# Decay rows sent through memory, an earlier gather turn and a reordered start in a hybrid mLSTM and mixture-of-experts step

### What is the reference?

```python
def mlstm_chunk_step(carry, inp):
    C, n, m = carry
    q, k, v, gi, lf = inp
    b = jnp.cumsum(lf, axis=-1)
    log_d = jnp.where(causal, b[..., :, None] - b[..., None, :] + gi[..., None, :], -jnp.inf)
    log_inter = b + m[..., None]
    m_t = jnp.maximum(log_inter, jnp.max(log_d, axis=-1))
    d = jnp.exp(log_d - m_t[..., None])
    inter = jnp.exp(log_inter - m_t)
    s = jnp.einsum('bhtd,bhsd->bhts', q, k) * d
    num = inter[..., None] * jnp.einsum('bhtd,bhdv->bhtv', q, C) + jnp.einsum('bhts,bhsv->bhtv', s, v)
    den = inter * jnp.einsum('bhtd,bhd->bht', q, n) + jnp.sum(s, axis=-1)
    h = num / jnp.maximum(jnp.abs(den), jnp.exp(-m_t))[..., None]
    ...
    n_new = decay[..., None] * n + jnp.einsum('bhs,bhsd->bhd', w_s, k)

# after the mixer: x = x + mix @ w_out, RMSNorm, router (top-1 group, top-2 experts in it), then
for e in range(N_EXPERTS):
    hid = jax.nn.silu(x @ w_gate[e]) * (x @ w_up[e])
    y = y + gates[..., e:e + 1] * (hid @ w_down[e])
```

### What was edited?

The decay rows A4 of a tile are written to a small tensor in HBM (ab_d) and read back into dexp, repeated over the partitions, by the SyncE stream; ScalarE takes the exponential in place. The matmuls with sel and sel itself are gone. In the first rounds TensorE's order is other: the transposes of x for tile 2 come ahead of the mix of tile 0, the values of tile 2 in two halves around its sums, and some q columns around the router. In the expert stage the gathered rows of block j + 1 are turned, into a tile of their own (xgS), before the products of block j, and only the scaling waits for block j's gate and up matmuls; the gather of the block after waits for the turn. The normaliser states are transposed by TensorE, copied to 4 partitions and stored from there as rows of 512 bytes. The final norm's weights go to another place.

```diff
@@ -75,6 +75,7 @@
 
     ids_d = nc.dram_tensor("ids_d", [TABLE, 1], I32).ap()
     h2_d = nc.dram_tensor("h2_d", [TOK, D], F32).ap()
+    ab_d = nc.dram_tensor("ab_d", [2, H, P], F32).ap()
     x1_d = nc.dram_tensor("x1_d", [TOK, D], F32).ap()
     YROWS = -(-(YBASE[NE] + (NB - NE) * BLOCK) // P) * P
 
...
@@ -190,6 +190,10 @@
         idraw = win[:, off:off + NP].bitcast(I32)
         off += NP
         idt = win[:, off:off + NP].bitcast(I32)
+        off += NP
+
+        xgS = win[:, off:off + KD * NP * 32].rearrange("p (k a i) -> p k a i", k=KD, a=NP)
+        assert off + KD * NP * 32 <= 15 * D
 
 
 
...
@@ -197,7 +201,7 @@
         ya = [win[:, (15 + i) * D:(16 + i) * D] for i in range(RING)]
         yb = [win[:, t * D:(t + 1) * D] for t in range(NT)]
         scrap = win[:, 10 * D:11 * D]
-        nfg = win[:, 14 * D:15 * D]
+        nfg = wout[:, 6, :]
 
         SOONER = list(range(NT - 4, NT)) + list(range(NT - 4))
         GROUPS = (range(0, 3), range(3, 6), range(6, NT))
...
@@ -341,9 +345,22 @@
                                  "a (k p) d -> p (a k) d", p=P)[:, half * FH:(half + 1) * FH, :]
                              ).then_inc(w_loaded[4 + half], 16)
 
+            def spread_a(t):
+
+                R = ROWS[t]
+                after(sp, "scan_ready", t + 1)
+                sp.dma_start(ab_d[t % 2, :, 0:R], A4[:, 0:R]).then_inc(S["ab_out"], 16)
+                after(sp, "ab_out", 16 * (t + 1))
+                after(sp, "num_done", t)
+                sp.dma_start(dexp[0:R, :, 0:R], ab_d[t % 2, :, 0:R].unsqueeze(0).broadcast_to([R, H, R])
+                             ).then_inc(S["ab_in"], 16)
+
             FILL = 4
+            spread_a(0)
             for t in range(NT):
                 R = ROWS[t]
+                if t + 1 < NT:
+                    spread_a(t + 1)
                 if t < FILL:
 
                     yz = ye_d[t * YROWS // FILL:(t + 1) * YROWS // FILL, :].rearrange("r (a b) -> (r a) b", b=P)
@@ -371,10 +388,10 @@
             for c in range(NP):
                 sp.wait_ge(first[c], 16)
             after(sp, "state_ready", NT)
+            after(sp, "nT_out", 1)
             for st, Co, no in ((Cp, C_prompt, n_prompt), (Cs, C_sample, n_sample)):
                 sp.dma_start(Co[0, 0].rearrange("h d v -> d h v"), st[:, :, 0:DH]).then_inc(S["stores"], 16)
-                sp.dma_start(no[0, 0:1].rearrange("a h d -> d h a"), st[:, :, DH:V1],
-                             allow_slow_non_contiguous=True).then_inc(S["stores"], 16)
+                sp.dma_start(no[0, 0], gt[:, 0 if st is Cp else 1, :]).then_inc(S["stores"], 16)
             sp.dma_start(m_prompt[0, 0:1].rearrange("a h -> h a"), mfin[:, (NT - 2) % 2:(NT - 2) % 2 + 1], allow_slow_non_contiguous=True).then_inc(S["stores"], 16)
             sp.dma_start(m_sample[0, 0:1].rearrange("a h -> h a"), mfin[:, 2:3], allow_slow_non_contiguous=True).then_inc(S["stores"], 16)
             after(sp, "ul_out", 1)
...
@@ -542,7 +556,7 @@
                 load_ids(row)
                 pool.wait_ge(ids_in, 16 * j)
 
-                pool.wait_ge(gx_ready, NP + j - 2)
+                pool.wait_ge(xt_raw, NP + j - 2)
                 add_quarter()
                 pool.wait_ge(carried, 2 * j - 2)
                 carry_wait()
@@ -620,11 +634,10 @@
 
             def decay_matrix(t):
                 R = ROWS[t]
-                after(act, "abc_done", t + 1)
+                after(act, "ab_in", 16 * (t + 1))
                 after(act, "hmt_ready", t + 1)
-                after(act, "num_done", t)
                 for h in range(H):
-                    last = a.activation(dexp[0:R, h, 0:R], bank(4, R, H, R)[:, h], ACT.Exp, bias=hmt[0:R, h:h + 1])
+                    last = a.activation(dexp[0:R, h, 0:R], dexp[0:R, h, 0:R], ACT.Exp, bias=hmt[0:R, h:h + 1])
                 last.then_inc(S["d_ready"], 1)
 
             def route_exps(t):
@@ -720,10 +733,11 @@
                     if i != 2:
                         v_out(i)
                     o_out(i)
+                if 1 <= i <= NT:
+                    decay_matrix(i - 1)
                 if i == 1:
                     gates_u(1)
-                if 1 <= i <= NT:
-                    decay_matrix(i - 1)
+                    v_out(2)
                 if 2 <= i:
                     route_exps(i - 2)
                 if i == 0:
@@ -734,8 +748,6 @@
                     gates_u(i)
                 if 1 <= i <= NT:
                     head_norm(i - 1)
-                    if i == 1:
-                        v_out(2)
                     mix_a(i - 1)
                 if i < NT:
                     head_exps(i)
...
@@ -983,8 +995,8 @@
                 link(v.tensor_tensor(den, den, hmt[0:R, 64:64 + H], ALU.max))
                 link(v.reciprocal(den, den))
                 v.tensor_tensor(isb[0:R, :, 0:DH], nsb[0:R, :, 0:DH], wide(den, [R, H, DH]), ALU.mult).then_inc(S["hv_ready"], 1)
-                if t < 2:
-                    h_evac(t + 2)
+                if t == 1:
+                    h_evac(3)
                 after(dve, "hs0", t + 1)
                 r = newton(R, sm[0:R, 16:20], sm[0:R, 24:28], 28, H, 1.0 / DH)
                 link(v.tensor_tensor(isb[0:R, :, 0:DH], isb[0:R, :, 0:DH], wide(r, [R, H, DH]), ALU.mult))
@@ -1002,7 +1014,7 @@
 
                 link(v.tensor_tensor_scan(bcs[:, 0:R], ones[0:H, 0:R], lf, 0.0, ALU.mult, ALU.add))
                 link(v.tensor_tensor_scan(mrun[:, b, 0:R], lf, gi, mprev, ALU.add, ALU.max))
-                after(dve, "abc_done", t)
+                after(dve, "ab_out", 16 * t)
                 link(v.tensor_tensor(A4[:, 0:R], bcs[:, 0:R], mrun[:, b, 0:R], ALU.subtract))
                 link(v.tensor_copy(m_after(t), mrun[:, b, R - 1:R]))
                 after(dve, "hmT_done", t)
@@ -1087,10 +1099,10 @@
                     h2_evac(i - 2)
                 if i == 0:
                     after(dve, "small_in", 16 * SMALL)
+                if i == 1:
+                    h_evac(2)
                 if i < NT:
                     gate_read(i)
-                if i == 1:
-                    gate_logs(1)
                 if 2 <= i:
                     partial_logits(i - 2)
                     logits(i - 2)
@@ -1103,6 +1115,8 @@
                     sigmoid_o(i)
                 if 1 <= i <= NT:
                     mix_b(i - 1)
+                    if i == 1:
+                        gate_logs(1)
                     numerators(i - 1)
                 if i == 0:
 
@@ -1129,6 +1143,8 @@
             for n in range(2):
                 last = v.tensor_copy(uout[:, n, :], B[4 + n][0:HIST, :])
             last.then_inc(S["ul_out"], 1)
+            after(dve, "nT_done", 1)
+            v.tensor_copy(gt[:, :, :], B[6][0:H, 0:2 * P].rearrange("p (a b) -> p a b", a=2)).then_inc(S["nT_out"], 1)
 
 
             NJ = NB + 1
...
@@ -1194,10 +1210,15 @@
             def gather_turn(j):
 
                 dve.wait_ge(gathered, 16 * NP * j)
-                v.transpose(xgT.rearrange("p k a i -> p a k i"), xg.rearrange("p a (i k) -> p a k i", k=KD)).then_inc(xt_raw, 1)
+                dve.wait_ge(gx_ready, NP + j - 1)
+                v.transpose(xgS.rearrange("p k a i -> p a k i"), xg.rearrange("p a (i k) -> p a k i", k=KD)).then_inc(xt_raw, 1)
+
+            def gather_scale(j):
+
                 dve.wait_ge(xt_raw, j + NP)
-                flat = xgT.rearrange("p k a i -> p k (a i)")
-                v.tensor_tensor(flat, flat, wide(g2m[:, :], [P, KD, NP * 32]), ALU.mult).then_inc(gx_ready, 1)
+                dve.wait_ge(gu_done, 4 * j + 4)
+                v.tensor_tensor(xgT.rearrange("p k a i -> p k (a i)"), xgS.rearrange("p k a i -> p k (a i)"),
+                                wide(g2m[:, :], [P, KD, NP * 32]), ALU.mult).then_inc(gx_ready, 1)
 
             def y_window(b, n, r):
 
@@ -1221,13 +1242,9 @@
                     v.transpose(yrow[:, :, 32 * m0:32 * m1].rearrange("p a (m i) -> p m a i", i=32),
                                 y_window(b, m1 - m0, r)).then_inc(y_ready, 1)
 
-            def turn(j):
-
-                dve.wait_ge(gu_done, 4 * j + 4)
-                gather_turn(j)
-
+            gather_turn(1)
             products(1, SLOTS[0][0])
-            turn(1)
+            gather_scale(1)
 
 
             link(v.tensor_tensor(thr, ecap[:, :], size, ALU.add))
@@ -1260,13 +1277,15 @@
             j0 = 1 + SLOTS[0][1]
             for r, count in SLOTS[1:]:
                 with dve.Fori(j0, j0 + count) as j:
+                    gather_turn(j)
                     products(j, r)
-                    turn(j)
+                    gather_scale(j)
                     results(j, r)
                 j0 += count
             with dve.Fori(NS + 1, nblocks) as j:
+                gather_turn(j)
                 products(j, RP)
-                turn(j)
+                gather_scale(j)
                 results(j, RP)
 
             def combine(n, src, t, done):
...
@@ -1335,11 +1354,16 @@
             def x_transposes(t):
```

(75 more changed lines are left out.)

### What does the profiler show before the change?

The page is one execution under the profiler, slowest core; times in us unless marked ns, Lnnn a source line. Parts: engine busy times, 40 slices in busy tenths (PEclk is TensorE's granted clock), DMA queues, the critical chain, the costliest instruction groups (busy, mean ns, idle before and its releaser), DMA issues. The chain is left out here.

```text
span 991.6 us, 16615 instructions
## 1 busy us (share of the span) xinstructions
PE 880.2 (89%) x6409; PEld 761.5 (77%) x6409; DVE 440.3 (44%) x1227; ACT 141.4 (14%) x441; POOL 210.4 (21%) x307
## 2 busy tenths in 40 slices
PE   6979999999999999999995299999999999999900
PEld 3974877869597795968853299999999999999900
DVE  2253464645536364363657544222223333222278
ACT  2121212121312212121121000000000000000022
POOL 2040030210303003030211422222222222221250
PEclk9998999999999999999997599999999999999965
DMA  9980715344100101000053699989988888888875
GB/s 333 294 280 1 217 49 147 88 139 128 43 22 1 65 1 43 1 10 35 1 210 130 53 244 349 334 317 326 336 324 309 322 321 324 319 310 310 303 237 229
DMA packets 95144, 186.05 MB, mean 188 GB/s; under 512 B 12805, under 2 KB 62817, under 8 KB 86894
## 3 DMA queue, kind: packets, MB, share of 16 engines
q1 hardware_dynamic: 77026, 156.96, 45.5%
q0 software_dynamic: 7328, 19.22, 6.8%
q10 hardware_dynamic: 10732, 9.08, 2.7%
HBM read 142.56 MB, written 42.65 MB: 187 GB/s over the span
## 5 line engine op out<-in xcount | busy, mean ns | idle before, releaser
L1326 PE MATMUL bank<-wout,win 128*128 128x130 f32 (+3 forms) x2048 | 250.3, 283 | 28.4 <-DVE wout L1192 18.2
L1326 PEld LDWEIGHTS bank<-wout,win 128*128 128x128 f32 x2048 | 247.2, 191 | 30.1 <-DVE wout L1192 18.2
L1326 PE MATMUL bank<-hT,win 128*128 128x128 f32 (+1 forms) x1536 | 182.4, 279 | 0.0
L1326 PEld LDWEIGHTS bank<-hT,win 128*128 128x128 f32 x1536 | 178.5, 192 | 1.5 <-issue 1.2
L1326 PE MATMUL bank<-win,hT 128*128 128x260 f32 (+3 forms) x512 | 123.2, 420 | 5.0 <-DVE hT L819 3.1
L1326 PE MATMUL bank<-win 128*128 128x130 f32 (+3 forms) x1024 | 123.8, 281 | 0.0
L1215 DVE TENSOR_TENSOR win<-bank,win 128x130 f32<-128x130 f32 (+3 forms) x64 | 19.2, 302 | 234.6 <-ACT win L758 218.4
L1326 PEld LDWEIGHTS bank<-win 128*128 128x128 f32 x1024 | 122.3, 190 | 0.0
L1326 PE MATMUL bank<-wout,mixT 128*128 128x512 f32 (+1 forms) x384 | 117.2, 487 | 1.8 <-ACT mixT L693 1.7
L1326 PEld LDWEIGHTS bank<-win,hT 128*128 128x128 f32 (+1 forms) x512 | 77.5, 174 | 46.4 <-issue 33.8
L1326 PEld LDWEIGHTS bank<-wout,mixT 128*128 128x128 f32 (+1 forms) x384 | 51.0, 163 | 58.0 <-issue 55.3
(11 more groups left out here) (290 smaller groups left out, 748.7 us busy)
## 6 DMA issues: line engine op xcount, KB each, us to landing
win<-in_w_gate SPq DMA_DIRECT2D x32, 1024.0 KB, 5.3
win<-in_w_up SPq DMA_DIRECT2D x32, 1024.0 KB
win<-in_w_down SPq DMA_DIRECT2D x32, 1024.0 KB
ye_d<-zeros SPq DMA_DIRECT2D x4, 4864.0 KB, 20.1
win<-in_w_in SPq DMA_DIRECT2D x4, 2048.0 KB, 19.5
xbuf<-in_x_prompt SPq DMA_DIRECT2D x8, 512.0 KB, 3.9
wout<-in_w_out SPq DMA_DIRECT2D x1, 4096.0 KB, 15.3
x_d<-xbuf SPq DMA_DIRECT2D x8, 512.0 KB, 2.6
```

Of the source, the lines that this page charges most:

```text
L1326: return nc.tensor.matmul(out, lhsT, rhs, start=first, stop=last)
```

### What were the times without the change?

| what | value |
|---|---|
| time, median of 3 runs | 994.58 us (993.15 to 995.28) |
| profiled execution's own time | 993.19 us |
| its span | 991.6 us |
| TensorE (PE) busy | 880.2 us, 89% |
| VectorE (DVE) busy | 440.3 us, 44% |
| ScalarE (ACT) busy | 141.4 us, 14% |
| GpSimd (POOL) busy | 210.4 us, 21% |
| granted TensorE clock, 0 to 50 us, 50 to 80 us, 110 to 500 us | 1.00, 0.85, 1.00 |
| granted TensorE clock, 500 to 550 us, 550 to 600 us | 0.85, 0.81 |
| first matmul of the first expert block | 563.7 us |
| DMA | 186.05 MB, mean 188 GB/s |

### Faster or slower?

Change in run time: -1.9%.

The changed kernel takes 976.93 us (median of 8 runs, 972.94 to 978.37) beside 995.29 us of the kernel before in the same session: ratio 0.9811, 95% interval 0.9794 to 0.9829. The forecast was 980.5 us in a range of 974 to 988. Their spans differ by 20.3 us, about 2 us more than the medians (18.4 us).

A forecast was written before the change was run, and what follows sets the result against it. TensorE was taken to bound both large stages. From 994.6 us, 6.4 for the decay rows and 8.5 for the head came off, giving 979.7; with 1 us allowed for new waits, 980.5 us was predicted, range 974 to 988.

The forecast's parts named there:

- The decay rows: Mixer: taking the matmuls that spread decay rows off TensorE gives 6.4 us, the DRAM round trip replacing them expected hidden.
- The early gather turn: Expert stage: takes 2.5 us of VectorE from a place where TensorE does not wait for it; gain 0.
- The start: Head of the kernel: reordered work, shorter waits and the head's own decay matmuls together give about 8.5 us.
- four waits: Head, TensorE: waits of 1.51, 1.17, 2.37 and 1.75 us, 6.8 in all, of which about 4.5 get covered.
- the value matmuls: Head: sixteen matmuls of 512 columns take 9.89 us against 7.03 later; shorter waits before them give about 2.5 back.
- the wait for the router's transposed rows: Near 110 us: a TensorE wait of 1.4 us for h2T, in part covered, gives 0.5 us.
- A saturated round: Mixer: eight spreading instructions cost 1.2 us without idle before them; six saturated prompt tiles give about 6 us.
- the first tile's own decay matmuls: Head: removing the first tile's matmuls that spread decay rows gives 1.1 us.
- The way to the other side: Mixer: late DRAM round trip stalls nine tiles 2 to 3 us each, about 1,000 us; chance of slower (over 0.2%) 0.06.
- The normaliser stores: Normaliser states stored as 512-byte rows: relieves DMA queues that no engine waits for; gain 0.

### Why was the prediction right, and what was mis-sized?

The forecast was 14 us faster; the kernel got 18.4 us faster (976.93 us from 995.29), inside the range but beyond its centre. **The main cause is the reordered start: put alone into the kernel before, it gave 12.2 us (ratio 0.9878, interval 0.9858 to 0.9899). The second is the decay rows through memory, which gave 8.8 us together with the 512-byte normaliser stores and only 1.8 us without them.** The early gather turn adds nothing that the times resolve. The parts add up to a little more than the whole (0.9878 times 0.9912 is 0.979, the whole is 0.981), within the intervals.

**The start: right mechanism, too small.** The forecast had 8.5 us, 1.1 of it for the first tile's decay matmuls, so 7.4 us for the new order of TensorE's work in the first rounds; that order alone measured 12.2 us, and 11.0 us in the trace where the last tile's mix begins. Its four waits shrank by 5.1 us (forecast 4.5) and the value matmuls by 2.7 us (forecast 2.5), as they run in 2 times 3.60 us instead of 9.89. The term that failed was the wait for the router's transposed rows, put at 0.5 us: TensorE's waits on h2T fell from 3.5 us in three to 1.5 us in one, as q columns now stand in front of the router in two rounds. That makes 9.8 us. A wait of 1.38 us for the transposed rows of tile 3 went as well, and one for the tile xbuf grew by 1.25 us. The rest to 11.0 us, and what the timed 12.2 us have beyond it, isn't explained.

The slow value matmuls are the clock. Over them the granted clock was 0.72, between the levels of 1.2 and 2.4 GHz, after TensorE had waited 2.37 and 1.75 us; with the waits filled it was 1.00. How much that gives back differs between executions: in the five traces with the old order these matmuls took 8.67 to 9.89 us, and the kernel before had the longest, so the forecast of 2.5 us was met by a trace at the favourable end. In the four traces with the new order they took 7.20 us each time.

**The decay rows: right in the full rounds, wrong in the first tile.** A saturated round was to lose 1.0 us and lost 0.89 (39.91 to 39.02 us). With the decay rows alone the last mix began 6.6 us earlier than in the kernel before and 5.8 to 5.9 us earlier than in two other kernels whose mixer is that of before. The 1.1 us for the first tile's own decay matmuls didn't come with the old order. With these matmuls gone TensorE waited 2.29 us there for GpSimd's pooling rows, which they had covered. Only together with the new order did their removal bring the first output projection forward, by 1.0 to 1.3 us (75.76 to 76.08 us in three kernels, 77.06 with the order alone). The way to the other side that the forecast named, a late round trip through memory, didn't come: in the changed kernel the reads land a median of 4.0 us after their issue, and ScalarE waited for one once, for 1.4 us. This row is ScalarE's whole list of waits for that transfer (us in total, times, longest):

```profile
ACT dexp L640 <- DMA dexp<-ab_d: 1.4, 1, 1.4
```

**The normaliser stores: the step that was wrong.** The forecast gave them nothing, as they "relieve DMA queues that no engine waits for". They are 1,024 packets of 4 bytes, issued just as the first expert block begins (561.97 to 563.65 us in the kernel before, its first expert matmul at 563.74). The gathers that fetch the next block's rows and the weights stand in the same 16 DMA engines. With the stores as rows of 512 bytes alone the kernel was 2.1 us faster. The first block took 26.9 to 27.1 us in all four kernels with such rows; with packets of 4 bytes it took 27.4, 28.5, 33.2, 33.2 and 35.0 us in five, one execution each, so these packets don't cost the block much every time. That is why the decay rows alone were worth 1.8 us: with the stores mended too the gain was 8.8 us. In the profiled execution without that, TensorE stood still for 5.3 us in the block, and its first 128 matmuls took 2.3 us longer at a lower granted clock (0.71 and 0.78 beside 0.85). That the stores lie behind the loss is shown by taking them away; what exactly TensorE waits for in a stop is not, for the profile names no releaser. Why the block stays short beside 4-byte stores in two kernels is open. The Trainium skill (DMA: Bandwidth & Descriptors, section "Queues, rings and completion order") says that each DMA engine goes round robin between its queue rows a packet at a time. The trace is in line with it: the gathers stand in a queue of their own, and still the packets of much the same gathers (0.80 and 0.84 MB) took 35.1% of the 16 engines' time beside the stores and 10.0% without them. The order of the queues itself is not shown here.

**The early gather turn: forecast zero, and zero in the whole, for another reason.** The forecast said that TensorE doesn't wait where VectorE turns (transposes) the gathered rows of the next block. True, but with the turn ahead of this block's products everything behind VectorE waits for the gather. Alone the turn made the kernel 2.5 us slower: VectorE waited 22.00 us for a gather that landed late beside the 4-byte stores, and the down matmuls came late. With the stores mended this wait is 7.5 us and ends before the products are due (waits of VectorE in the first block, kernel after; us in total, times, longest):

```profile
DVE win L1236 <- ACT win L770: 8.5, 4, 3.4
DVE win L1214 <- DMA wout<-h_d,win: 7.5, 1, 7.5
```

In most later blocks (11 of the 15 in the kernel before) TensorE stands still for a short time without a releaser, and the turn moves that stop. Timelines around one of them, first of the kernel before (the last gather's issue, then the stop), then of the kernel after:

```profile
708.09 0.95 POOL L518 DMA_INDIRECT wout<-h_d,win  x1 [0.30 <-issue]
...
711.18 9.22 PE L1326 MATMUL bank<-wout,win 128*128 128x130 f32 x81 [1.21 <-issue]
```

```profile
694.72 0.94 POOL L532 DMA_INDIRECT wout<-h_d,win  x1 [0.30 <-issue]
...
697.23 1.96 PE L1345 MATMUL bank<-wout,win 128*128 128x130 f32 x16 [0.82 <-issue]
```

The stop begins 0.9 us (709.97) and 0.8 us (696.41) after the last gather's issue is over, at the 47th and at the 93rd of TensorE's records of the block: it goes with the gathers and not with a place in the code, for with the turn alone TensorE's instructions are those of before, and its stops too came after 88 to 94 records. In sum the stops fell from 10.2 to 7.0 us, and the stretch from the second to the last block took 324.2 to 324.6 us in the three traces with the turn and 325.7 to 329.4 us in the six without it. Yet the whole change without the turn timed at 0.9819 of before, with it at 0.9811. So it stays open whether the 3 us are real in the time; the intervals allow anything from 2 us against the turn to 4 us for it.

### What carries over to other kernels?

Look for the transfer of single elements that nobody waits for, and ask what else is in the DMA engines while it drains: here 1,024 packets of 4 bytes cost 2.1 us by themselves and about 5 us (8.8 less 1.8 and 2.1) of what another change had gained. Before work is taken off the busiest engine, look at what it covers: the first tile's decay matmuls gave nothing by themselves, as they had hidden a wait for GpSimd. Price a reordering by every wait in the rounds that it touches, not by the longest ones only, and check after each gain in one stage that the stage behind it keeps its length. A part that loses when tried alone (the turn, 2.5 us) may be harmless once another part has removed what it waited for, so try parts in pairs before dropping one.

### What did the runs show of the hardware?

- TensorE's stops without a releaser come shortly after the last gather's issue (0.9 and 0.8 us in the two timelines above) and move with it. What they are is open. In the kernel with the early turn alone, the DMA view of 578 to 582 us, ahead of the end of a stop of 2.70 us, has one packet of an instruction queue:

```profile
q0 software_dynamic: 91, 0.20, 38.1%
q1 hardware_dynamic: 82, 0.07, 36.2%
q14 instruction: 1, 0.01, 5.0%
```

  5.0% of 16 engines over 4 us is 3.2 us for that one packet; with 512-byte stores alone, one packet of an instruction queue (q8) took 0.3% of 16 engines over 32 us (560 to 592 us), 1.5 us. The Trainium skill (Runtime: NRT & Kernel Launch, section "Instruction fetch mechanics") says that an engine's instructions come in blocks of 16 KiB through a DMA queue of its sequencer, and that a taken branch to a block that isn't loaded stalls on its fetch. A late fetch would fit this one stop. The traces speak against it as the cause of the others: no packet of an instruction queue is recorded in the 3.62 us stop of the kernel with the decay rows alone (566 to 576 us), nor around seven of the short stops of the kernel before (615 to 622, 638 to 645, 706 to 712, 730 to 735, 752 to 758, 776 to 781 and 799 to 804 us).
- The clock at the end of the mixer differs between executions of nearly the same code. After the same wait of 2.69 us for the decay factors (dcy), the eight pooling matmuls took 1.13 us in the kernel after and 2.04 us in the whole change without the turn, and the groups behind them alike (1.91 and 1.93 us instead of 1.04 and 1.06). The granted clock there was 1.00 and 0.50, the upper and the lower of its two levels. From the last mix to the first expert matmul the first of these kernels took 60.4 us and the second 63.9 us.
